# State-space core with doubled exponent and decay-row buffers, and exponents made four heads ahead

**Profile.** How to read it: one execution, slowest core, us unless ns; L and a number is a source line. 1 busy time by engine, 2 the same in 40 slices (tenths; PEclk the granted TensorE clock), 3 DMA queues, 4 the chain that set the end, 5 groups by cost and what they waited for, 6 DMA issues and landing times. The chain is left out here.

```text
span 2002.1 us, 24595 instructions
## 1 busy us (share of the span) xinstructions
PE 1956.0 (98%) x9953; PEld 1631.5 (81%) x9953; DVE 1288.1 (64%) x1797; ACT 715.2 (36%) x1007; POOL 212.0 (11%) x151
## 2 busy tenths in 40 slices
PE   7999999999999999999999999999999998999998
PEld 4788888878888878888888888888888996688897
DVE  5755546678788576554767555466776578947654
ACT  4522222242311332223224222222434545735542
POOL 1000000100065200000110000001000003530001
PEclk9999999999999999999999999999999999999999
DMA  9544435543440254442655443355443445655554
GB/s 365 203 150 147 132 107 179 166 151 106 169 163 1 84 189 145 150 147 80 197 154 174 152 147 128 111 174 171 141 139 114 147 143 163 207 169 169 189 161 135
DMA packets 279302, 306.46 MB, mean 153 GB/s; under 512 B 9459, under 2 KB 249748, under 8 KB 277398
## 3 DMA queue, kind: packets, MB, share of 16 engines
q1 hardware_dynamic: 275398, 293.57, 46.0%
q10 hardware_dynamic: 3792, 11.33, 1.5%
HBM read 298.44 MB, written 6.43 MB: 152 GB/s over the span
## 5 line engine op out<-in xcount | busy, mean ns | idle before, releaser
L1756 PE MATMUL banks<-xhl,wh 128*128 128x512 f32 (+1 forms) x1756 | 664.9, 379 | 6.8 <-DVE xhl L1129 2.4
L1758 PE MATMUL banks<-xhl,wl 128*128 128x512 f32 (+1 forms) x1756 | 662.2, 377 | 0.0
L1757 PE MATMUL banks<-xhl,wh 128*128 128x512 f32 (+1 forms) x1756 | 662.1, 377 | 0.0
L1049 DVE TENSOR_TENSOR wl<-raw,wh 128x2048 fp32r<-128x2048 f32 (+2 forms) x193 | 398.7, 2066 | 236.8 <-ACT wh L622 231.5
L622 ACT ACTIVATE wh<-raw 128x2048 fp32r<-128x2048 f32 (+1 forms) x200 | 347.1, 1735 | 538.6 <-PE banks L1758 477.8
L1756 PEld LDWEIGHTS banks<-xhl,wh 128*128 128x128 f32 x1756 | 331.1, 189 | 75.7 <-DVE xhl L1129 5.7
L1758 PEld LDWEIGHTS banks<-xhl,wl 128*128 128x128 f32 x1756 | 331.0, 188 | 60.7
L1757 PEld LDWEIGHTS banks<-xhl,wh 128*128 128x128 f32 x1756 | 331.0, 189 | 59.2
L1756 PE MATMUL banks<-gh,wh 128*128 128x512 f32 (+1 forms) x704 | 255.4, 363 | 3.8 <-DVE wl L1049 3.8
L1757 PE MATMUL banks<-gl,wh 128*128 128x512 f32 (+1 forms) x704 | 255.2, 362 | 0.0
L1758 PE MATMUL banks<-gh,wl 128*128 128x512 f32 (+1 forms) x704 | 255.2, 362 | 0.0
(11 more groups left out here) (281 smaller groups left out, 2069.9 us busy)
## 6 DMA issues: line engine op xcount, KB each, us to landing
raw<-in_ffn_in SPq DMA_DIRECT2D x88, 1024.0 KB, 5.1
raw<-in_ffn_out SPq DMA_DIRECT2D x64, 704.0 KB, 4.6
ada_rawf<-in_ada_rest SPq DMA_DIRECT2D x60, 512.0 KB, 3.4
ada_rawo<-in_ada_rest SPq DMA_DIRECT2D x48, 512.0 KB, 3.3
raw<-in_mb_in_w SPq DMA_DIRECT2D x24, 1024.0 KB, 5.4
raw<-in_hy_in_w SPq DMA_DIRECT2D x12, 1024.0 KB, 5.2
afb<-decays SPq DMA_DIRECT2D x32, 256.0 KB, 3.8
raw<-in_mb_out_w SPq DMA_DIRECT2D x8, 1024.0 KB, 6.1
```

The lines of the kernel that those rows point to most:

```text
L1049: dve.tensor_tensor(wl[n_slot][:, 0:cols], raw[r_slot][:, 0:cols], wh[n_slot][:, 0:cols].bitcast(F32), ALU.subtract).then_inc(w_lo, 1)
L1756: pe.matmul(dst, h, x_hi, start=start, stop=False)
L1757: pe.matmul(dst, h, x_lo, start=False, stop=False)
L1758: return pe.matmul(dst, l_, x_hi, start=False, stop=stop)
```

**Timings so far.**

| | before |
|---|---|
| time, median of 3 runs | 2005.96 us (2005.37 to 2007.53) |
| span of the profiled execution | 2002.1 us |
| TensorE busy | 1956.0 us (98%) |
| VectorE busy | 1288.1 us (64%) |
| ScalarE busy | 715.2 us (36%) |
| GpSimd busy | 212.0 us (11%) |
| first and last start of the heads' exponents | 1659.2 and 1735.2 us |
| idle time of VectorE before `token_major(8)` | 4.32 us (from 1660.3 us) |

**Task.**

```python
def segsum(a):
    T = a.shape[-1]
    cs = jnp.cumsum(a, axis=-1)
    diff = cs[..., :, None] - cs[..., None, :]
    return jnp.where(jnp.tril(jnp.ones((T, T), dtype=bool)), diff, -jnp.inf)

def ssd_chunked(xdt, da, bm, cm, init):
...
    a_cs = jnp.cumsum(a, axis=-1)
    decay_in = jnp.exp(segsum(a))
    cb = jnp.einsum('bclgn,bcsgn->bgcls', cc, bc)
    y_diag = jnp.einsum('bgcls,bgrcls,bcsgrp->bclgrp', cb, decay_in, x)
...
    y_off = jnp.einsum('bclgn,bcgrpn,bgrcl->bclgrp', cc, prev_states, jnp.exp(a_cs))
    return (y_diag + y_off).reshape(b, L, G, R, P), final
```

**Change tried.** Exponent rows get eight buffers instead of four (with eight semaphores), and `dm` four instead of two; the new ones lie where the context half of `xb` was, so the load into the first of them waits until the eight transposes that read it are done. VectorE makes the exponents of heads 0 to 3 ahead of the loop, and in the loop those of head h+4 behind the products of head h. SyncE waits for the readers of head h-8 rather than h-4 before it loads exponent rows h. GpSimd's wait moves by two heads with the exponents. The order of the loads and the eight decay buffers stay.

```diff
         afb = [core(f"afb{i}", [2, L]) for i in range(HPG)]
+        afb += [at(f"afb{HPG + i}", [P, 2, L], F32, big + (24 + 2 * i) * KB) for i in range(HPG)]
         dm = [core(f"dm{i}", [2 * P]) for i in range(2)]
+        dm += [at(f"dm{2 + i}", [P, 2 * P], F32, big + (32 + i) * KB) for i in range(2)]
...
             for h in range(HEADS):
-                if h >= HPG:
-                    sp.wait_ge(d_done, h - 3)
-                    sp.wait_ge(e_done, h - 3)
-                sp.dma_start(afb[h % HPG][:], afscr[0, h].partition_broadcast(P)).then_inc(afb_in[h % HPG], 16)
+                if h == HPG:
+                    sp.wait_ge(tr_mm, 8)
+                if h >= 2 * HPG:
+                    sp.wait_ge(d_done, h - 7)
+                    sp.wait_ge(e_done, h - 7)
+                sp.dma_start(afb[h % (2 * HPG)][:], afscr[0, h].partition_broadcast(P)).then_inc(afb_in[h % (2 * HPG)], 16)
                 if h + CS_AHEAD < HEADS:
                     decay_rows(h + CS_AHEAD)
...
-                d_ = dm[h % 2]
+                d_, af = dm[h % HPG], afb[h % (2 * HPG)]
...
-                act.wait_ge(afb_in[r], 16 * g + 16)
+                act.wait_ge(afb_in[h % (2 * HPG)], 16 * (h // (2 * HPG)) + 16)
...
             def exponents(h):
 
-                g, r = h // HPG, h % HPG
-                af, d_ = afb[r], dm[h % 2]
-                dve.wait_ge(afb_in[r], 16 * g + 16)
-                if h >= 2:
-                    dve.wait_ge(e_done, h - 1)
+                af, d_ = afb[h % (2 * HPG)], dm[h % HPG]
+                dve.wait_ge(afb_in[h % (2 * HPG)], 16 * (h // (2 * HPG)) + 16)
+                if h >= HPG:
+                    dve.wait_ge(e_done, h - 3)
...
-            exponents(0)
-            exponents(1)
+            for h in range(HPG):
+                exponents(h)
...
-                if h + 2 < HEADS:
-                    exponents(h + 2)
+                if h + HPG < HEADS:
+                    exponents(h + HPG)
...
                 if h >= HPG:
-                    pool.wait_ge(d_done, h - 1)
+                    pool.wait_ge(d_done, h + 1)
```

More of the change, by code:

```diff
@@ L393, in build @@
         s_mask = sem("s_mask")
-        afb_in = [sem(f"afb_in{i}") for i in range(HPG)]
+        afb_in = [sem(f"afb_in{i}") for i in range(2 * HPG)]
         cb_mm = sem("cb_mm")
@@ L998, in _ @@
                 g, r = h // HPG, h % HPG
-                d_ = dm[h % 2]
+                d_, af = dm[h % HPG], afb[h % (2 * HPG)]
                 if r == 1 and g + 1 < GROUPS:
                     d_x(g + 1)
-                act.wait_ge(afb_in[r], 16 * g + 16)
+                act.wait_ge(afb_in[h % (2 * HPG)], 16 * (h // (2 * HPG)) + 16)
                 if g:
                     act.wait_ge(m_done, h - 3)
-                act.activation(ee[r][:, P:2 * P], afb[r][:, 0, P:L], ACT.Exp, bias=tk[:, 0, h:h + 1])
-                act.activation(ee[r][:, 2 * P:3 * P], afb[r][:, 1, 0:P], ACT.Exp, bias=tk[:, 1, HEADS + h:HEADS + h + 1])
+                act.activation(ee[r][:, P:2 * P], af[:, 0, P:L], ACT.Exp, bias=tk[:, 0, h:h + 1])
+                act.activation(ee[r][:, 2 * P:3 * P], af[:, 1, 0:P], ACT.Exp, bias=tk[:, 1, HEADS + h:HEADS + h + 1])
                 if g and r == 3:
```

**Effect.** The edit hardly moved the run time (+0.47%).

The changed kernel takes 2013.45 us (2012.71 to 2018.66), the kernel before beside it 2005.66 us (2005.36 to 2007.53): slower, ratio 1.0047, 95% interval 1.0035 to 1.006. The profiled execution took 2012.91 us, its span is 2010.9 us. The title's "decay-row buffers" is inexact: doubled are the buffers of the exponent rows (`afb`) and of the exponents (`dm`), while the decay rows keep their eight.

The account below looks back on a forecast made before the run. Late groups were taken as bound by a loop of queued exponent-row loads through VectorE and TensorE; 10.7 us of waits plus 2 us for the clock gave 2018.5 us, 8 in 10 between 2011 and 2028.

Parts of the forecast that it names:

- more exponent buffers don't help: SyncE's queue in the state-space core: exponent-row loads wait for decay buffers, so extra exponent buffers gain nothing.
- The loop: Late groups of the core: the chain closes over four heads, taking 10.9 us in place of 7.8.
- TensorE's part: In the loop: from products' end to the next but one carry-in's end, 5.00 us.
- issue 0.47: In the loop: from carry-in's end to SyncE's issue of the exponent rows, 0.47 us.
- landing 3.8: In the loop: exponent rows land 3.8 us after their issue.
- VectorE's part: In the loop: exponents and products together, about 1.6 us.
- 10.7 us of waits: Core: total loss from late exponent rows, 10.7 us, passed on by the serial normalisation behind.
- 0.9 early: Core: an early wait of about 0.9 us.
- 3.05 in each of three late groups: Late core: three groups of four heads lose 3.05 us each to the longer loop.
- 0.6 in the one ahead of these: Core: the group before the three late ones loses about 0.6 us.
- the clock's term: TensorE pauses about 3 us per group; a stretch with such pauses had clock 0.83, so 2 us are added.
- moving two heads' exponents into idle time: Heads 30 and 31 no longer load VectorE near the core's end; worth little, as TensorE is full there.

Follow-up runs that it names:

- the four others: Follow-up kernels: changed kernel with decay rows one head ahead (1.0006); kernel before with five (1.0106) or one (1.0007); doubled buffers, exponents two heads ahead (0.9997).

**Why the prediction was right.**

The forecast was slower, 2018.5 us, between 2011 and 2028; the time was 2013.45 us against 2005.66 us before, a ratio of 1.0047 (1.0035 to 1.006).

**The main cause: the loads of exponent rows stayed where they were in SyncE's queue while their reader moved two heads ahead.** Rows of head h are issued behind decay rows of head h+2, and those wait for a buffer that TensorE frees with the carry-in product of an earlier pair. VectorE then waited six times, 10.0 us in all, for exponent rows that it had never waited for before. Two runs show that it is the queue. With the changed kernel's decay rows put one head ahead of the exponent rows instead of three, and nothing else altered, the wait shrank to 1.1 us and the time went back to that of the kernel before (ratio 1.0006, 0.9996 to 1.0015). With the unchanged kernel's decay rows put five heads ahead, the wait appeared in a kernel without the change (22.9 us, ratio 1.0106).

**The buffers.** The forecast that more exponent buffers don't help held: the doubled buffers with the exponents still two heads ahead gave a ratio of 0.9997 (0.9987 to 1.0007). The Trainium skill, "Perfetto Trace Analysis", section "Optimization Strategy", says that a gap that repeats on an engine that should be saturated can mean too little room in SBUF for the next tile. The trace here has such a gap, 2.10, 2.95 and 3.00 us in successive groups, in the kernel with more buffers; what the loads waited for was a free buffer of another tile, the decay rows ahead of them in the queue, and the altered order of the loads removed the gap with no buffer added.

**The loop.** Forecast: carry-in to carry-in over four heads 10.9 us in place of 7.83, made of TensorE's part 5.00, issue 0.47, landing 3.8 and VectorE's part 1.6. Measured 10.4 to 10.7 between the late exponents that waited: the loads that the loop waits for landed in about 3.5 us (3.46 and 3.62 in the chain), less than the median of 3.8 that the sum used; the other parts came out as forecast (5.01, 0.46 and about 1.5 in the last turn).

**The sum.** The forecast rise was about 12.7 us and the measured one 7.8, so the time came out in the lower part of the range. Forecast 10.7 us of waits: 0.9 early, 3.05 in each of three late groups, 0.6 in the one ahead of these. Measured over the core, first products to the gating of the last group, 8.47: 0.81, about 0.1 in the two groups between, 2.60, 2.65 and 2.83, and 0.53 given back at the end, where two heads' exponents are gone. So in the core the landing time was sized too long, and the gain at the end was left out; the rest of the excess is the clock's term.

**The clock.** Forecast: 2 us for TensorE's pauses. This term was wrong. The pauses came (1.93, 2.60 and 2.76 us in the last groups) and the granted clock stayed at 1.00 from there to the end of the core; the fall came behind the core (0.74 against 0.91), where only about 0.4 us more went (44.61 against 44.25 us). That is no more than other kernels differ by: with the changed kernel's decay rows one head ahead, and a clock of 0.91, the same way took 44.53 us. What decides isn't settled by these runs, and the length of a pause alone doesn't: in the run with the unchanged kernel's decay rows five heads ahead the clock fell behind a pause of 4.01 us (0.64 over the next stretch, in a turn of 14.78 us) and behind one of 2.38 us (0.50 from 1707 to 1709 us). At the core's start a pause of 2.77 us (2.76 after the change) runs into a stretch of 0.83 in both kernels. The Trainium skill, "TensorE: Matmul & The Clock Gate", section "HAM oscillation — how this bites in real kernels", describes a loop in which waits for loads bring the clock down again and again. The run with five heads ahead looks like it in part; the waits described there are longer than the changed kernel's pauses, so that kernel is no test of it.

**Why nothing is won even without the wait.** The forecast that moving two heads' exponents into idle time is worth little, as TensorE is full at the end, held: with the rows in time, VectorE was busy 7.41 of the core's last 11 us, TensorE all 11.00, and the core took 71.42 us against 71.31.

**Outside the core.** The profiles' spans differ by 8.8 us and the core by 8.47; the stretches ahead and behind differ by -2.1 and 2.5 us. Ahead of the core the change adds the exponents of two heads, and they did go into idle time: from the first exponents to the first products it is 9.48 us in both profiles (1659.15 to 1668.63 and 1657.02 to 1666.50). The start itself varies as much from kernel to kernel (first products at 1665.6 to 1668.6 us in the four others). Behind the core the four others took 263.7 to 264.7 us, three of them no slower than the kernel before; the changed kernel took 264.6 and the kernel before 262.2. So it is the profile of the kernel before that stands apart there, and nothing shows these 2.5 us to be the change's.

**What to carry to other kernels.**

When a reader is moved ahead, move its loads ahead in the queue too, and look at what stands in front of them there: a load is as early as the latest wait of any load before it, whatever buffers it has itself. Before a prefetch distance is raised, read for one tile the time from issue to landing and the time that the reader now leaves; where the second is smaller, the queue closes a loop through the other engines, and its length is the new time of a turn. Work taken off an engine pays only as far as the engine beside it isn't full.

**What the runs showed of the hardware that was not expected.**

VectorE's first exponent instruction, with two operands in SBUF, takes 0.34 us alone and about 0.72 us when GpSimd is in a product of its own. In the kernel before one starts at 1724.71 and takes 0.72; GpSimd's product before it is at 1724.00 and takes 1.27, and the next exponent instruction starts 0.08 us behind its end (start, duration):

```profile
1724.00 1.27 POOL L1741 TENSOR_TENSOR csx<-csx,csb 128x512 f32<-128x512 f32 x1 [0.84 <-DVE dm L1578]
...
1725.35 0.34 DVE L1578 SCALAR_TENSOR_TENSOR dm<-afb,tkd 128x128 f32<-128x128 f32 x1
```

The Trainium skill, "SBUF — State Buffer", section "SBUF: two separate sides", says that VectorE with two SBUF inputs and GpSimd take a shared pair of ports for a whole instruction, the other being blocked (VectorE's only against a GpSimd instruction that reads SBUF, as here); the trace agrees. When VectorE waits for rows, GpSimd is done by then, so these clashes lessen: 14 of the 32 first exponent instructions took over 0.5 us before, 7 after the change, and 13 in the changed kernel with the rows in time again. Groups in the core before and after (line, engine, operation, tiles, count | busy us, mean ns | idle us ahead):

```profile
L1577 DVE SCALAR_TENSOR_TENSOR dm<-afb,tkd 128x128 f32<-128x128 f32 x32 | 16.3, 510 | 0.0
```

```profile
L1580 DVE SCALAR_TENSOR_TENSOR dm<-afb,tkd 128x128 f32<-128x128 f32 x32 | 13.5, 422 | 10.3 <-DMA afb<-decays 10.0
```

The waits of 10.0 us thus went with 2.8 us less busy time (16.3 to 13.5); with the rows in time again it was 15.7.
